# Moving spreads, seeds, splits and a sum in a two-block transformer kernel

**Profiler page.** One profiled execution on the slowest core, in us unless ns is written; L12 is line 12 of the kernel. 1 busy time (PEld: TensorE's weight loads), 2 busy tenths in 40 slices (PEclk: granted clock), 3 DMA queues, 4 the chain that ended last, 5 costly groups with the idle time before them and its releaser, 6 DMA issues. The chain is left out here.

```text
span 2938.5 us, 48523 instructions
## 1 busy us (share of the span) xinstructions
PE 2808.3 (96%) x19890; PEld 2247.0 (76%) x19890; DVE 1604.6 (55%) x1907; ACT 1120.5 (38%) x1781; POOL 1325.8 (45%) x987
## 2 busy tenths in 40 slices
PE   7999788999999999999999999999999899999999
PEld 6777677778878876788888888677787678866677
DVE  5555444863465434555555554767768435357661
ACT  5433223554311123424444444333323335567310
POOL 1331213677645430347777775211211457745552
PEclk9999999999999999999999999999999999999999
DMA  5342433343171111122322233131234524421243
GB/s 206 108 158 95 129 89 95 109 139 90 36 229 43 50 51 44 43 79 88 99 88 92 88 97 104 36 94 52 86 99 139 164 85 123 127 83 62 68 139 127
DMA packets 318509, 288.93 MB, mean 98 GB/s; under 512 B 47858, under 2 KB 270249, under 8 KB 315610
## 3 DMA queue, kind: packets, MB, share of 16 engines
q1 hardware_dynamic: 318042, 285.89, 31.8%
q10 hardware_dynamic: 256, 0.07, 0.0%
HBM read 214.86 MB, written 70.65 MB: 97 GB/s over the span
## 5 line engine op out<-in xcount | busy, mean ns | idle before, releaser
L855 POOL TENSOR_TENSOR op_lo<-w_raw,op_hi 128x512 fp32r<-128x512 f32 x172 | 222.1, 1299 | 238.3 <-ACT op_hi L844 237.7
L280 PE MATMUL ps<-h_hi,w_hi 128*128 128x512 f32 x960 | 310.3, 404 | 5.3 <-POOL w_lo L177 3.7
L280 PE MATMUL ps<-h_lo,w_hi 128*128 128x512 f32 x960 | 297.9, 392 | 0.0
L280 PE MATMUL ps<-h_hi,w_lo 128*128 128x512 f32 x960 | 297.5, 391 | 0.0
L161 POOL TENSOR_TENSOR w_hi<-w_raw,ones 128x1024 fp32r<-128x1024 f32 x54 | 132.0, 2444 | 300.9 <-PE ps L280 161.2
L280 PEld LDWEIGHTS ps<-h_hi,w_hi 128*128 128x128 f32 x960 | 179.2, 189 | 62.2 <-issue 22.9
L280 PEld LDWEIGHTS ps<-h_hi,w_lo 128*128 128x128 f32 x960 | 181.2, 189 | 38.9
L280 PEld LDWEIGHTS ps<-h_lo,w_hi 128*128 128x128 f32 x960 | 181.0, 189 | 38.7
L177 POOL TENSOR_TENSOR w_lo<-w_raw,w_hi 128x1024 fp32r<-128x1024 f32 x30 | 73.1, 2437 | 303.8 <-ACT w_hi L172 303.8
L164 POOL TENSOR_TENSOR w_lo<-w_raw,w_hi 128x1024 fp32r<-128x1024 f32 x54 | 145.4, 2693 | 4.2
L1784 DVE TENSOR_TENSOR x_t<-x_t,ps 128x512 f32<-128x512 f32 x144 | 96.2, 685 | 83.7 <-PE ps L910 56.8
(11 more groups left out here) (736 smaller groups left out, 7321.1 us busy)
## 6 DMA issues: line engine op xcount, KB each, us to landing
w_raw<-in_w_in_dram SPq DMA_DIRECT2D x91, 512.0 KB, 4.8
mix_gates<-mix_sig SPq DMA_DIRECT2D x64, 256.0 KB, 2.3
w_raw<-in_w_up_dram SPq DMA_DIRECT2D x32, 512.0 KB, 4.2
w_raw<-in_w_down_dram SPq DMA_DIRECT2D x32, 512.0 KB, 3.5
kv_raw<-in_w_kv_dram SPq DMA_DIRECT2D x16, 512.0 KB, 6.0
mix_gate_b<-mix_gates SPq DMA_DIRECT2D x32, 256.0 KB, 4.6
mlp_t3h<-mlp_kept_t SPq DMA_DIRECT2D x6, 1024.0 KB, 5.0
mlp_t3l<-mlp_kept_t SPq DMA_DIRECT2D x6, 1024.0 KB, 4.9
```

Source lines behind the costliest of these rows:

```text
L280: last = pe.matmul(o, w[:, s, k], a[:, k - offset, (half + h) * width:(half + h + 1) * width], start=(k == kts[0] and w is c.w_hi and a is ...
L855: pool.tensor_tensor(self.lo(o)[:], src, self.hi(o)[:].bitcast(F32), ALU.subtract).then_inc(self.pooled, 1)
```

**Starting point.**

- median of 3 runs: 2940.22 us (2939.74 to 2941.72)
- profiled execution, its own time: 2940.22 us
- its span: 2938.5 us
- TensorE matmul busy: 2808.3 us (96%)
- VectorE busy: 1604.6 us (55%)
- ScalarE busy: 1120.5 us (38%)
- GpSimd busy: 1325.8 us (45%)

**Reference program.**

```python
def first_block(x, mem, ...):
    h = rms_norm(x, norm_mix)
    p = h @ w_in                       # ..., ga, gb: the two gates of the mix
    out_a = rwkv7_branch(r, k, v, wd, ad, gd, ...)   # ends with a norm per head, a bonus and a gate
    out_b = short_conv_branch(cb, cc, cx, conv_w)
    merged = (sigmoid(ga + bg_a) * (out_a @ w_proj_a)
              + sigmoid(gb + bg_b) * (out_b @ w_proj_b))
    x = x + merged @ w_out_mix
    x = x + memory_cross_attention(rms_norm(x, norm_xattn), ...)
    hm = rms_norm(x, norm_mlp)
    x = x + square(relu(hm @ w_up)) @ w_down
    return rms_norm(x, norm_final)     # the second block opens with another rms_norm of this
```

**Change tried.** Four orders change; no operation is added or taken away, and no buffer moves.
TensorE spreads the squares behind down products 2 and 3 of the last MLP group instead of 1 and 4, and VectorE takes them in turns 3 and 4 instead of 3 and 6.
In the middle MLP groups ScalarE copies both D seeds of the first down pair behind the three roundings instead of between them.
In the first gates ScalarE does root 1 and gate tile 2 ahead of the first two roundings, splits of t1 come behind those of t3 and t2 on VectorE, `add_fifth(0)` comes behind the apply of part 1, and two of the `act_late` copies move.

```diff
@@ xo_mlp, TensorE
-                    if g == GROUPS - 1 and n in (1, 4):
-                        norm.pe_spread_squares(pe, n // 4)
+                    if g == GROUPS - 1 and n in (2, 3):
+                        norm.pe_spread_squares(pe, n - 2)
@@ xo_mlp, ScalarE, act_second
-                s.round(act, next_o + 7)
-                s.round(act, next_o + 8)
-                seed_down(g, 0, "D", 0)
-                s.round(act, next_o + 9)
-                seed_down(g, 0, "D", 1)
+                for n in (7, 8, 9):
+                    s.round(act, next_o + n)
+                for side in range(2):
+                    seed_down(g, 0, "D", side)
                 s.round(act, next_o + 10)
@@ xo_mlp, VectorE
-                        if n in (3, 6):
+                        if n in (3, 4):
                             dve.wait_ge(late.added, 2 * (n - 1))
-                            late.dve_constant(dve, norm, n // 6)
+                            late.dve_constant(dve, norm, n - 3)
@@ first_gates, ScalarE
                 t.act_begin(act, 3)
-                weights.done(act, 0, 2)
+                side.act_root(act, 1)
+                gate_tile(2)
                 for m in (0, 1):
                     s.round(act, m)
-                act.wait_ge(h12_read, 1)
-                for j in range(HK - 1):
+                for j in range(HK):
+                    if j == 0:
+                        act.wait_ge(h12_read, 1)
+                    if j == HK - 1:
+                        t.act_round(act, 3, 3)
                     act.wait_ge(t.formed[3], j + 1)
                     t.act_round(act, 1, j)
-                side.act_root(act, 1)
-                gate_tile(2)
-                t.act_round(act, 3, 3)
-                t.act_round(act, 1, 3)
                 t.act_round(act, 2, 3)
+                t.act_round(act, 4, 3)
                 weights.done(act, 0, 3)
                 s.round(act, 2)
                 gate_tile(3)
                 s.round(act, 3)
-                t.act_round(act, 4, 3)
...
                     seed_u(p)
-                    if p == 1:
-                        side.act_late(act, 2)
...
-                    gate_quarter(p, 0)
                     if p == 0:
                         side.act_late(act, 1)
+                    gate_quarter(p, 0)
...
                     gate_quarter(p, 3)
+                    if p == 0:
+                        side.act_late(act, n)
@@ first_gates, VectorE
-                form(3, 3)
-                t.first_split(dve, 0)
-                t.first_split(dve, 1)
-                form(3, 2)
-                t.first_split(dve, 2)
-                form(3, 4)
-                t.first_split(dve, 3)
-                split_t(3, 2)
-                split_t(3, 3, 4)
+                form(3, 3, 2, 4)
+                split_t(3, 3, 2)
+                for j in range(HK):
+                    t.first_split(dve, j)
+                split_t(3, 4)
                 side.dve_invert(dve, 1)
-                add_fifth(0)
                 side.dve_apply(dve, 1)
...
                     else:
+                        add_fifth(p)
                         side.dve_finish(dve, 1)
```

**Outcome.** The kernel now needs 0.58% more time.

| | before | after |
|---|---|---|
| median | 2941.36 us (2939.74 to 2947.44, 5 runs) | 2962.61 us (2954.91 to 2963.59, 5 runs) |
| ratio | | 1.0058 (95%: 1.0047 to 1.0068), +17.1 us (13.8 to 20.0) |
| span of the profiled execution | 2938.5 us | 2960.5 us |
| TensorE matmul busy | 2808.3 us | 2814.0 us |

The change makes the kernel slower, by 0.6%. The ratio is not the quotient of the two medians of five, which lie 21.3 us apart: over all 30 runs the kernel after has a median of 2959.42 us, 16.8 us above the 2942.67 us that the kernel before took over 31 runs.

The account below looks back on a forecast made before the run. TensorE was taken to bound the kernel where the change acts, so only its waits count: 2940.2 + 5.5 (squares) + 1.6 (clock) + 0.8 (gates), seeds 0, gave 2948 us, 2942 to 2951.5 in 8 of 10 cases.

Parts of the forecast that it names:

- the seeds: Middle MLP groups: TensorE waits nowhere there, so moving the seed copies is worth 0.
- the gates: First gates: new waits for GpSimd's remainder and the fifth product's sum, against a 2.14 us wait that goes; net +0.8 us.
- the squares: Last MLP group: TensorE stands 6 us at the second spreading, +5.5 us, and the lower clock costs +1.6 us.
- VectorE has no backlog to hide it: Last MLP group: VectorE waits for TensorE at 1848.79, so its chain to the stage's end moves along, +5.5 us.
- the clock would fall behind it: Last MLP group: 6 us of idleness should cost as much as 2.14 us did, 1.6 us: +1.6 us.
- GpSimd's remainder: First gates: it ends near 556 instead of 551.9; the second product waits about 2 us, 0.7 of them waited today.
- the sum of the fifth product: First gates: it comes behind the apply, near 566 instead of 561.02, another 2 us of waiting.
- a wait of 2.14 us for the squares of the norm per head: First gates: this wait at 569.18 goes, in return for the new waits.
- the slow clock behind the old wait: First gates: after 2.14 us of idleness the clock was 0.84 for 10 us, 1.6 us lost.
- The way to no slowdown: Tail recovers 2.7 us, no lower clock, gates save 3.7 us: 2939.3 us; chances 0.04 faster, 0.32 same.

**Why the prediction was wrong.**

The direction was right, the size was not: 2948 us (2942 to 2951.5) was forecast, +7.9 us; the kernel after took 2962.61 us in the median of five runs, and by the ratio (1.0058) the change costs 17.1 us (13.8 to 20.0). With one place changed at a time, the seeds cost 7.4 us where 0 was forecast, the gates 3.8 for 0.8, and the squares 5.9 for 7.1.

**The main cause of the outcome, and the step that failed, is the seeds.** A D seed is ScalarE's copy of a partial sum into the PSUM bank to which TensorE's next product adds. The prediction said that TensorE waits nowhere in the middle groups of the MLP, so moving these copies there is worth 0. They cost 7.4 us: with their order changed alone the kernel took 2950.32 against 2942.67 us. That nobody waits for an instruction says that it is early enough where it stands, not by how much. The margin can be read from the kernel before (timelines of ScalarE, then of TensorE):

```profile
1371.04 0.57 ACT L1451 COPY ps<-ps 128x512 f32<-128x512 f32 x1 [1.97 <-PE ps L910]
1372.32 0.62 ACT L844 CAST op_hi<-w_raw 128x512 fp32r<-128x512 f32 x1 [0.70 <-POOL w_raw L860]
1372.84 0.58 ACT L1451 COPY ps<-ps 128x512 f32<-128x512 f32 x1
```

```profile
1372.20 0.39 PE L910 MATMUL ps<-hid_t4h,op_hi 128*128 128x512 f32 x1
```

The first seed (first row) ends at 1371.61, and the product that adds to it (operand t4) starts at 1372.20: a margin of 0.59 us. The rounding of a weight tile that the change puts ahead of it (second row, the third of the three roundings) starts only at 1372.32, when GpSimd's sum has come, and takes 0.62 us. So the seed would start 1.8 us later, where the second seed starts here, and end about 1.2 us behind the product's start. The kernel after shows this in six groups: six waits of 1.11 to 1.12 us, 6.7 us in all, and the period of the groups grew from 76.2 to 77.6 us, 6 x 1.36 = 8.2 us:

```profile
1381.60 0.50 PE L910 MATMUL ps<-hid_t4h,op_hi 128*128 128x512 f32 x1 [1.11 <-ACT ps L1451]
```

The four rows ahead of it stood in the trace of the kernel before, so the loss could have been estimated from them, as six times 1.2 us or about 7.2. The prediction asked only whether anybody waits for the seeds, and not when the rounding gets its input. With both seeds behind the first two of the three roundings but ahead of the third the kernel took 2942.26 us and no wait was left, so the third rounding's wait for GpSimd is the cause, and not that the seeds stand together.

**The squares came out near the forecast, by errors that nearly cancel.** The prediction said that the second spreading of the squared means, in the last MLP group, would stand some 6 us for VectorE to have used the bank, 5.5 us of it new; that VectorE has no backlog to hide it; and that the clock would fall behind it: 5.5 + 1.6 = 7.1 us. With that change alone the kernel took 2947.23 us, +5.9 (2.9 to 8.5), and 6.2 by the trace. The path was right, the sizes were not. TensorE waited 5.13 us, where the kernel before waited 0.65, so 4.5 us are new:

```profile
1842.15 1.13 PE L972 MATMUL ps<-ident,norm_mlp_squares 128*128 128x128 f32 x8 [0.65 <-DVEq L995]
```

From the last matmul of product 3 to the first of product 5 the trace shows 14.7 us in place of 7.4, so the lower clock took the other 2.8 of 7.3 us (granted clock 0.71 over the 10 us behind the wait). VectorE's last operations then took back 1.1 us. For about 4 us TensorE multiplied at 0.63 us a matmul, with 0.425 us from one start to the next where 0.23 is usual: 1.2 in place of 2.4 GHz. The Trainium skill ("TensorE: Matmul & The Clock Gate", section "Wait — 56ns, not 53.3ns?") gives 426.7 ns from start to start for 512 columns while the array is cold and 215.7 once it is warm; the trace agrees with the first and shows 10 to 15 ns more than the second.

**The gates were mis-sized, and for another reason than named.** The prediction gave them +0.8 us: two new waits of about 2 us each, for GpSimd's remainder (less 0.7 us that it took as waited today) and for the sum of the fifth product, against a wait of 2.14 us for the squares of the norm per head that would go. These terms do not give 0.8: they sum to 1.2 us, and to -0.4 if the slow clock behind the old wait (1.6 us) goes too. The 0.7 us of today were no wait for the remainder either: TensorE waited 0.67 us there for a copy by ScalarE. With the gates changed alone the kernel took 2945.64 us, +3.8 (1.2 to 6.8), and 2.4 us by the trace. The wait of 2.14 us did go and the clock stayed at 1.00. The waits put down to the remainder came to 0.7 us in all and the one for the sum to 0.6.

The large new wait, 3.5 us in four pieces, is for the four splits of t1 (VectorE's subtractions that make the low parts of an operand), which no step of the prediction had. In the kernel after they stand behind splits of t3 and t2 for which VectorE waits 2.19 and 0.32 us on ScalarE's roundings, and they start at 556.00 in place of 547.53 us. Then they ran while GpSimd formed three remainders, and took 6.71 us, 1.68 each. In the kernel before two of the four met GpSimd's work as well, but early enough that TensorE did not wait for them, and one that met none took 0.68:

```profile
547.53 3.17 DVE L3149 TENSOR_TENSOR h_lo<-mix_t1raw,h_hi 128x512 fp32r<-128x512 f32 x2
...
551.95 0.68 DVE L3149 TENSOR_TENSOR h_lo<-mix_t1raw,h_hi 128x512 fp32r<-128x512 f32 x1
```

```profile
557.04 5.12 POOL L855 TENSOR_TENSOR gate_op_lo<-w_raw,gate_op_hi 128x512 fp32r<-128x512 f32 x3
```

The last row is GpSimd in the kernel after, during the splits. The Trainium skill ("SBUF — State Buffer", section "Who interferes with whom") says that a VectorE instruction with two SBUF inputs contends with a GpSimd instruction that reads SBUF. The trace agrees: both inputs of the splits are in SBUF, and 0.68 becomes 1.68 us. The split of t4 behind them, with one input in PSUM, took 0.68 us beside a GpSimd sum. Which of the gates' moves costs most was not tried apart.

**The way to no slowdown** that the prediction named (VectorE's last operations recovering 2.7 us, no lower clock, the wait in the gates going without new ones) did not come: they recovered 1.1 us, the clock fell, and the gates gained new waits.

**What to carry to other kernels.**

Before an instruction is moved on an engine that runs in order, read two times for it: its end against the start of what consumes it, and when the instruction that it is put behind gets its inputs. "Nobody waits for it" is a margin of unknown size; here it was 0.59 us, and a rounding that waited for a third engine used it up in each of six groups. A wait that is moved from behind a long product to ahead of it shows the other engine's chain, which the product had hidden: here 0.65 us of waiting became 5.13.

**What the runs showed of the hardware.**

The granted clock stayed at 1.00 over six single waits of about 1.1 us with 76 us of work between them, and over four waits of 0.67 to 1.43 us within 7 us in the gates. It fell behind the wait of 2.14 us in the kernel before (0.84 from 570 to 580 us) and behind the waits of 5.1 us (0.78 over the next 10 us in the kernel after, 0.71 with the squares alone).

A wait cost TensorE more than its length: in the middle groups each wait of 1.11 to 1.12 us lengthened the period of the groups by 1.36 us, at a clock of 1.00.

The same merge code, run by kernels that are alike up to there, had its longest wait at 2.9 us in one execution and at 5.4 to 6.5 us in three others; a difference of 4 us between two profiles can thus come from no change at all, and only the runs or a third profile tell. What sets the length of that wait was not tried.
